# Output projection, modulation columns, RWKV entry and front reordered, and one accumulator of FFN rows with two scatter-adds of 64 rows a block

### What is the reference?

```python
mod = silu(c) @ w_ada + b_ada                      # six vectors: shift, scale, gate, twice
h = rms_norm(x) * (1.0 + sc_m) + sh_m
proj = h @ w_in
mixed = concat([rwkv7(proj), stick_breaking_attention(proj), multiscale_pool(proj)])
x = x + gt_m * (mixed @ w_out)
h = rms_norm(x) * (1.0 + sc_f) + sh_f
# 64 experts, top 6 by token; slots are padded
y = (silu(xb @ w_gate[e]) * (xb @ w_up[e])) @ w_down[e]        # a block of slots
routed = segment_sum(y * wts[:, None], slot_tok)
x = x + gt_f * (routed + swiglu_shared(h))
return rms_norm(x) * g_final
```

### What was edited?

Six places change. (1) In the front, x stands row-wise in `hT`, its transpose in the other large tensor `mixed`; the squares are summed along rows on ScalarE, and 8 columns of inverse norms are spread by small matmuls. (2) Masks are made by GpSimd in the front, and two zeroings come after the first scaling. (3) The host reorders the modulation weights, so that each product reads 128 contiguous columns. (4) RWKV's engines no longer wait together for all zeroings and masks. (5) In the output projection VectorE adds the squares, the sums of columns are small matmuls, and the transposes of rows stand between the products; the rows are saved in the router's block. (6) One accumulator of FFN rows: shared rows are added by indirect DMA, and each block's 128 rows by two indirect DMAs of 64 rows, the second after the first has landed.

```diff
-    accd = nc.dram_tensor("ffn_rows", [2 * (T + P), D], F32).ap()
-    SECOND = T + P
+    accd = nc.dram_tensor("ffn_rows", [T + P, D], F32).ap()
...
-                last = nc.tensor.matmul(out_[:, g * DK + j:g * DK + j + 1], sums[:, g, j::DK], ones[:, 0:1],
+                last = nc.tensor.matmul(out_[:, g * DK + j:g * DK + j + 1], sums[:, g, j * P:(j + 1) * P], ones[:, 0:1],
...
# front: ScalarE and TensorE
+                act.wait_ge(Sn.sem, Sn.here())
+                a(nc.scalar.activation(sq[:], xt[i], ACT.Square, accum_out=rcol[:, i:i + 1]))
...
-                a(nc.scalar.activation(sq[k], xT[:, k, :], ACT.Square), f"sq{k}")
...
-            for k in range(DK):
-                pe.wait_ge(Sn.sem, Sn.at(f"sq{k}"))
-                for h in range(NH):
-                    last = nc.tensor.matmul(bank[5 + h][:], ones[:], sq[k][:, h * HALF:(h + 1) * HALF],
-                                            start=(k == 0), stop=(k == DK - 1))
...
+                    last = nc.tensor.matmul(bank[5 + h][:, q * P:(q + 1) * P], rcol[:, i:i + 1].to_broadcast([P, P]), ident[:],
+                                            start=True, stop=True)
...
# attention: VectorE
-            nc.vector.memset(o, 0.0).then_inc(masks, 1)
-            nc.vector.memset(osq, 0.0).then_inc(masks, 1)
-            nc.vector.memset(gcols[:, 0:1], 0.0).then_inc(masks, 1)
-            nc.vector.tensor_tensor(negge[:], lt[:], ident[:], ALU.add).then_inc(masks, 1)
...
+            dve.wait_ge(xT_saved, 16)
+            dve.wait_ge(scaled, DK)
+            nc.vector.memset(o, 0.0).then_inc(zeroed, 1)
+            nc.vector.memset(osq, 0.0).then_inc(zeroed, 1)
...
# RWKV: TensorE
-            pe.wait_ge(zeroed, ZEROED)
...
                     project("k")
+                    if i == 0 and hf == 0:
+                        pe.wait_ge(zeroed, ZEROED)
...
+                    if i == 0 and hf == 0:
+                        pe.wait_ge(masked, MASKED)
...
# output projection: TensorE
+        def rows(pe, t, j):
+            pe.wait_ge(Vo.sem, Vo.at(f"x1_{2 * j + 1}"))
+            for g, b in enumerate((4, 7)):
+                if j >= 1:
+                    pe.wait_ge(So.sem, So.at(f"row{j - 1}{g}"))
+                for q in range(4):
+                    i = 4 * g + q
+                    last = nc.tensor.transpose(bank[b][:, q * P:(q + 1) * P], xT[:, j, i * P:(i + 1) * P], ident[:])
+                t(last, f"row{j}{g}")
...
+                if n == 4:
+                    rows(pe, t, 0)
+                if n % 2 and n < 2 * DK - 1:
+                    rows(pe, t, n // 2 - 1)
                 for k in KORDER:
                     last = product(n, k)
                 t(last, f"o{n}")
-                if n % 2:
-                    sums(pe, t, n // 2 - 2)
...
# router: GpSimd, at the end of the block
+            pool.wait_ge(x1_saved, 16 * TT)
+            for i in range(SH_EARLY):
+                pool.wait_ge(Sq.sem, Sq.at(f"sh{2 * i + 1}"))
+                pool.indirect_dma_start(accd, bass.IndirectOffsetOnAxis(ap=row_of[:, i:i + 1], axis=0), trows[i], None,
+                                        compute_op=ALU.add).then_inc(sh_saved, 16)
+            pool.wait_ge(sh_saved, 16 * SH_EARLY)
...
# expert loop: GpSimd
-                            pool.indirect_dma_start(accd, bass.IndirectOffsetOnAxis(ap=tok_out[q % 2][:], axis=0),
-                                                    y[q3 % 2][:], None, compute_op=ALU.add).then_inc(added, 16)
+                            pool.indirect_dma_start(accd, bass.IndirectOffsetOnAxis(ap=tok_out[q % 2][0:HB, 0:1], axis=0),
+                                                    y[q3 % 2][0:HB], None, compute_op=ALU.add).then_inc(added, 16)
+                            pool.wait_ge(added, b * 32 + 16)
+                            pool.sem_inc(passed, 1)
+                            pool.indirect_dma_start(accd, bass.IndirectOffsetOnAxis(ap=tok_out[q % 2][0:HB, 1:2], axis=0),
+                                                    y[q3 % 2][HB:P], None, compute_op=ALU.add).then_inc(added, 16)
...
-                            pool.wait_ge(added, b * 16 + 16)
+                            pool.wait_ge(added, b * 32 + 32)
                             pool.sem_inc(add_done, 1)
...
# final stage
-                sp.dma_start(acc2[:, i, :], accd[SECOND + i * P:SECOND + (i + 1) * P, :]).then_inc(a_in[i], 16)
...
-                v(nc.vector.tensor_tensor(acc[:, i, :], acc[:, i, :], acc2[:, i, :], ALU.add), f"sum{i}")
...
# host
+    ada = arrays["in_w_ada"]
+    arrays["in_w_ada"] = ada.reshape(*ada.shape[:2], 6, P, -1).transpose(0, 1, 2, 4, 3).reshape(ada.shape).copy()
```

More of the change, by code:

```diff
@@ L219, in build @@
     rstd = at_ctx(early, "rstd", [P, T])
+    negge = at_ctx(early, "sb_negle", [P, P])
+    negone = at_ctx(early, "sb_negone", [P, P])
+    cap = at_ctx(early, "sb_cap", [P, P])
+    xT = mixed[:, 0:DK, :]
     xT_saved = sem("xT_saved")
     with ExitStack() as s:
-        xT = hT
         WA = 4
@@ L226, in build @@
         cc = at_ctx(s, "cc", [P, DK])
+        sq = at_ctx(s, "fr_sq", [P, D])
+        rcol = at_ctx(s, "fr_rcol", [P, TT])
         Tn, Vn, Sn, Pn = phase("front")
@@ L230, in build @@
         c_in, b_in = sem("c_in"), sem("b_in")
-        xt = [mixT[:, i, :] for i in range(TT)]
-        sq = [mixT[:, k, :] for k in range(DK)]
+        xt = [hT[:, i, :] for i in range(TT)]
         block = s.enter_context(nc.Block())
@@ L281, in _ @@
             blocks(near_lt, lt, 16)
-            p(pl.tensor_tensor(far_lt[:], lt[:], near_lt[:], ALU.subtract), "masks")
+            p(pl.tensor_tensor(far_lt[:], lt[:], near_lt[:], ALU.subtract))
+            p(pl.tensor_tensor(negge[:], lt[:], ident[:], ALU.add))
+            p(pl.tensor_scalar(negge[:], negge[:], -1.0, None, ALU.mult))
+            p(pl.tensor_scalar(negone[:], ones[:], -1.0, None, ALU.mult))
+            p(pl.tensor_scalar(cap[:], gt[:], 3.0e38, None, ALU.mult))
+            p(pl.memset(gcols[:, 0:1], 0.0))
         @block.scalar
@@ L324, in _ @@
                     t(last, f"x{i}{n}")
-            for k in range(DK):
-                pe.wait_ge(Sn.sem, Sn.at(f"sq{k}"))
-                for h in range(NH):
-                    last = nc.tensor.matmul(bank[5 + h][:], ones[:], sq[k][:, h * HALF:(h + 1) * HALF],
-                                            start=(k == 0), stop=(k == DK - 1))
-                    if k == DK - 1:
-                        t(last, f"sum{h}")
+            pe.wait_ge(Vn.sem, Vn.at("rstd"))
+            for h in range(NH):
+                for q in range(4):
+                    i = 4 * h + q
+                    last = nc.tensor.matmul(bank[5 + h][:, q * P:(q + 1) * P], rcol[:, i:i + 1].to_broadcast([P, P]), ident[:],
+                                            start=True, stop=True)
+                t(last, f"rstd{h}")
             pe.wait_ge(Vn.sem, Vn.at(f"ada{DK - 1}"))
@@ L357, in _ @@
                 weight_rows(v, asum, wada[k % WA], k, f"ada{k}")
-            inv(0)
-            inv(1)
+                if k == 1:
+                    dve.wait_ge(Sn.sem, Sn.at("rms"))
+                    v(nc.vector.reciprocal(rcol[:], rcol[:]), "rstd")
             dve.wait_ge(b_in, 16)
@@ L392, in build @@
         g_in = sem("sb_g_in")
-        masks = sem("sb_masks")
-        cap = at_ctx(s, "sb_cap", [P, P])
+        zeroed = sem("sb_zeroed")
         steps = [(e, g, j) for g, j in NSTEP for e in range(2)]
@@ L542, in _ @@
         def _(dve):
-            nc.vector.memset(o, 0.0).then_inc(masks, 1)
-            nc.vector.memset(osq, 0.0).then_inc(masks, 1)
-            nc.vector.memset(gcols[:, 0:1], 0.0).then_inc(masks, 1)
-            nc.vector.tensor_tensor(negge[:], lt[:], ident[:], ALU.add).then_inc(masks, 1)
[L547 to L550, removed]
             for k in range(DK):
-                if k == 0:
-                    dve.wait_ge(xT_saved, 16)
-                nc.vector.scalar_tensor_tensor(out=hT[:, k, :], in0=hT[:, k, :], scalar=mod[:, SC_M, k:k + 1],
+                nc.vector.scalar_tensor_tensor(out=hT[:, k, :], in0=xT[:, k, :], scalar=mod[:, SC_M, k:k + 1],
                                                in1=rstd[:], op0=ALU.mult, op1=ALU.mult).then_inc(scaled, 1)
+            dve.wait_ge(xT_saved, 16)
+            dve.wait_ge(scaled, DK)
+            nc.vector.memset(o, 0.0).then_inc(zeroed, 1)
+            nc.vector.memset(osq, 0.0).then_inc(zeroed, 1)
+            dve.wait_ge(zeroed, 2)
             for k in range(DK - 2):
@@ L606, in _ @@
         def _(pe):
-            pe.wait_ge(masks, 7)
             with pe.Fori(0, PAIRS) as i:
@@ L927, in _ @@
             pl = nc.gpsimd
-            for n in "rkv":
-                pl.memset(u[n][:, 0:1], 0.0).then_inc(zeroed, 1)
+            for X in (Tr, Vr, Sr, Pr):
+                pl.sem_inc(X.sem, X.total())
+            for x in (last_ln, cur, u["k"][:, 0:1], u["r"][:, 0:1], u["v"][:, 0:1], E1["y1"], E1["g1"], E1["v1"]):
```

(117 more changed lines are left out.)

56 lines of the change are left out of this document (25 added, 31 removed).

### Where does the old version spend its time?

One profiled execution on the slowest core, in us unless ns is written; L12 is line 12 of the kernel. 1 busy time (PEld: TensorE's weight loads), 2 busy tenths in 40 slices (PEclk: granted clock), 3 DMA queues, 4 the chain that ended last, 5 costly groups with the idle time before them and its releaser, 6 DMA issues. The chain is left out here.

```text
span 2031.1 us, 38789 instructions
## 1 busy us (share of the span) xinstructions
PE 1860.6 (92%) x12344; PEld 924.6 (46%) x12345; DVE 795.8 (39%) x1390; ACT 849.3 (42%) x1117; POOL 374.7 (18%) x556
## 2 busy tenths in 40 slices
PE   6989898889989988989978999999999999999991
PEld 4434343356566557667633543333333333333330
DVE  6852525635446545621168512222222222222224
ACT  3352535323234333411180145555555555555553
POOL 0030302101111101110003312222222222222220
PEclk8989999979999999999989999999999999999996
DMA  9800100300010100060040378999999999999957
GB/s 383 317 25 0 31 0 0 65 0 2 3 34 3 34 2 3 2 238 7 0 179 8 135 268 288 314 336 335 340 340 338 349 361 338 340 336 329 328 155 269
DMA packets 112546, 346.96 MB, mean 171 GB/s; under 512 B 15040, under 2 KB 36928, under 8 KB 109888
## 3 DMA queue, kind: packets, MB, share of 16 engines
q1 hardware_dynamic: 91072, 282.13, 37.5%
q0 software_dynamic: 19584, 60.31, 12.5%
q10 hardware_dynamic: 1792, 3.17, 0.4%
HBM read 298.92 MB, written 57.67 MB: 176 GB/s over the span
## 5 line engine op out<-in xcount | busy, mean ns | idle before, releaser
L2091 PE MATMUL bank<-hT,ex_xT 128*64 128x512 f32 x1056 | 467.3, 595 | 1.4 <-ACT ex_xT L2148 1.4
L2093 PE MATMUL bank<-ex_wgu,ex_xT 128*64 x1056 | 467.3, 595 | 0.0
L2126 ACT ACTIVATE hT<-ex_wgu 128x2048 f32 x134 | 255.2, 1905 | 58.0 <-DVEq L2195 58.0
L2091 PEld LDWEIGHTS bank<-hT,ex_xT 128*64 128x64 f32 x1056 | 139.2, 137 | 271.5 <-issue 263.7
L2106 PE MATMUL bank<-hT,ex_hidT 128*64 128x512 f32 x536 | 244.4, 599 | 2.7 <-ACT hT L2131 2.7
L2109 PE MATMUL bank<-ex_wd,ex_hidT 128*64 x536 | 244.3, 598 | 0.0
L2208 DVE TENSOR_TENSOR ex_sig<-ex_sig,bank 128x256 f32<-128x256 f32 x66 | 27.8, 422 | 476.0 <-ACT ex_sig L2158 476.0
L2158 ACT ACTIVATE ex_sig<-bank 128x256 f32<-128x256 f32 x66 | 25.3, 383 | 309.4 <-PE bank L2093 309.4
L2093 PEld LDWEIGHTS bank<-ex_wgu,ex_xT 128*64 128x64 f32 x1056 | 139.2, 137 | 0.0
L2131 ACT ACTIVATE hT<-ex_wd 128x2048 f32 x66 | 126.0, 1909 | 0.0
L2106 PEld LDWEIGHTS bank<-hT,ex_hidT 128*64 128x64 f32 x536 | 67.9, 136 | 124.9 <-issue 117.0
(11 more groups left out here) (506 smaller groups left out, 3181.5 us busy)
## 6 DMA issues: line engine op xcount, KB each, us to landing
ex_wgu<-in_w_exp_gu SPq DMA_DIRECT2D x64, 2048.0 KB, 9.6
ex_wd<-in_w_exp_down_rows SPq DMA_DIRECT2D x64, 1024.0 KB, 10.2
ada_late<-in_w_ada SPq DMA_DIRECT2D x8, 2048.0 KB, 8.3
wada<-in_w_ada SPq DMA_DIRECT2D x8, 1024.0 KB, 10.7
ex_wgu<-ffn_rows SPq DMA_DIRECT2D x16, 512.0 KB, 9.3
h_rows<-ex_wgu SPq DMA_DIRECT2D x9, 512.0 KB, 2.9
mixed<-in_x SPq DMA_DIRECT2D x8, 512.0 KB, 7.7
x_transposed<-hT SPq DMA_DIRECT2D x1, 4096.0 KB, 17.4
```

The costliest lines, as they stand in the source:

```text
L2091: nc.tensor.matmul(bank[2 + q % 2][HB:P, :], xbT[q % 2][:, k, HB:P], b_gu[:, k * GU:(k + 1) * GU], start=(k == 0), stop=(k == DK - 1))
L2093: last = nc.tensor.matmul(bank[2 + q % 2][0:HB, :], xbT[q % 2][:, k, 0:HB], wgu[:, bass.ds(slot, 1), k, :].rearrange("p b n -> p (b n)"), ...
L2126: nc.scalar.activation(b_gu[:, h * KH * GU:(h + 1) * KH * GU], wgu[:, bass.ds(slot, 1), h * KH:(h + 1) * KH, :].rearrange("p b k n -> p (b ...
```

### How long did it take before?

| | |
|---|---|
| median of 3 runs | 2034.82 us (2034.12 to 2038.98) |
| the profiled execution | 2032.85 us, span 2031.1 us |
| TensorE matmul busy | 1860.6 us (92%) |
| VectorE, ScalarE, GpSimd busy | 39%, 42%, 18% |
| expert loop, rough | 1181 to 1989 us, 67 adds of 128 rows |
| add of 128 rows, issue to landing, 1400 to 1900 us | 7.1 / 9.1 / 10.0 us (min / median / max) |
| gather of rows, issue to landing, 1250 to 1950 us | 5.0 / 7.9 / 10.6 us |
| DMA over 1250 to 1950 us | mean 332 GB/s |
| TensorE's wait at the start of RWKV (L1006, for GpSimd's queue) | 7.0 us, once |
| mask operations of VectorE ahead of the first scaling | 47.51 to 50.16 us |

### Did it help?

The kernel now needs 8.5% more time.

The changed kernel takes 2211.59 us (median of 4 runs, 2201.67 to 2214.28) against 2036.28 us before on the same chip: ratio 1.0851, 95% interval 1.0813 to 1.0890, so 8.5% slower. The profiled execution has a span of 2212.5 us, 181.4 us more than before.

What follows compares the result with a forecast made beforehand. TensorE bounded the expert loop at 12.14 us a block; after the change, GpSimd's serial adds would, at 13.0 us. Savings outside the loop net 34 us, the loop loses 57: 2035 - 34 + 57 = 2058 us, range 1998 to 2110.

Steps and rivals of the forecast that it cites:

- The direction: Whole kernel: slower, chance 0.53, against faster 0.37 and within 0.3% 0.10.
- the 5.05 us at which the cycle would fit: Expert loop: if a half add lands within 5.05 us, TensorE's 12.14 us still holds and the kernel ends near 2001 us.
- The size of the loop's loss: Expert loop: two half adds of 5.5 us plus 2.0 make 13.0 us a block, over 12.14; 57 us more.
- The lags: Expert loop, landing to next start: 1.17 us over the turn, 0.85 us between the halves, 2.0 us a block.
- the gather that now stands in front of the next first half: Expert loop: the gather now precedes the next block's first half in the same queue; no size given.
- front and late modulation: Front products 7.77 to about 4.5 us, late products some 6 us, masks 2.6 us off VectorE's path: 12 us saved.
- entry of RWKV: Entry of RWKV: TensorE's wait of 7.0 us shrinks, 6 us saved.
- output projection: Last products to the router's first scaling: 22.4 us becomes 9, less 2 in the product loop; 14 us saved.
- final stage: End of the kernel: half the row loads and all eight additions go, 9 us saved.
- router's end: Router block: it now waits for its shared adds, 3 us lost.
- the 2 us of the product loop: Output projection: 2 us in the product loop, counted within the 14 us saved.
- The adds of the last two blocks: End of the expert loop: these adds run as four in a row, 4 us lost.

### Why was the prediction wrong?

**The main cause.** The kernel became 8.5% slower because GpSimd waits, in every block of the expert loop, for the first 64 rows to land before it starts the second 64. With the two adds back to back and no wait the kernel took 2005.9 us; with that one wait put between them it took 2197.6 us. The wait makes a cycle on GpSimd of two landings and two lags, 15.17 us on average, where TensorE needs 12.1 us a block. With only two result buffers, VectorE can be at most two blocks ahead of GpSimd, so the loop runs at GpSimd's pace. Two accumulators with one add of 128 rows, and the other changes kept, took 2005.5 us.

**The direction, and the cycle as the reason: right.** The prediction said that two adds in a row would form a cycle longer than TensorE's block, so the kernel would be slower, with savings elsewhere outweighed. The trace shows it: 454.9 us of GpSimd's idle time ended with its own add landing, and it waited for VectorE's result only twice in 67 blocks. The forecast of the direction was a narrow one, though: it gave slower a chance of 0.53, and hung on a half add of 5.5 us against the 5.05 us at which the cycle would fit. The runs bear this condition out: with most of the weight fetches left out the halves landed in 4.7 and 5.1 us (medians), the cycle fitted, and the changed kernel took 2009 us.

**The size of the loop's loss: wrong, and this step failed.** The prediction put each half at 5.5 us, somewhat over half of the 9.1 us that a whole add took under load, and had no row of a 64-row add to go by. It got 13.0 us a block and 57 us in all, and so 2058 us, with 2110 as the upper bound. Measured: medians of 8.0 us for the first half and 4.9 us for the second. The 67 landings of each half have means of 7.5 and 5.6 us, together 13.1 us, not 11.0. (GpSimd's idle time agrees for the first: 454.9 / 67 + 1.45 = 8.24 us from the first start to the second, less a lag of 0.76, is 7.5 us.) The lags, put at 2.0 us, were 2.0: 0.77 us between the halves and a mean of 1.25 us over the turn. So the mean block was 15.17 us against 12.06 before, and the stretch from the first add to the last landing grew by 208.8 us, not by the 57 us in the loop and 4 us at its end that the sum had.

**What was mis-sized in it.** Without traffic an add of 128 rows landed in 6.3 to 6.5 us and one of 64 rows in 4.4 to 4.8 us: halving the rows saves 1.7 us, and about 3 us stay. The Trainium skill, in "DMA: Bandwidth & Descriptors", section "Anatomy of one DMA", splits a GpSimd DMA into a fixed part of about 2 us and a part that goes with the bytes; this trace agrees that most of a small add is fixed, though its fixed part, which holds the 1.4 us of the start, is larger. With weight traffic the add of 128 rows took 9.1 us, 2.7 more, and the first half 8.0, 3.3 more than the 4.7 us of the kernel with few weight fetches. So the surcharge for traffic isn't halved with the rows. It falls on the halves that meet a 2 MB fetch: the 63 of 134 half adds that ran beside one for over 3 us landed in a median 8.1 us, the other 71 in 4.8. The error was to take one reduced surcharge for each half. Two halves of 5.5 us leave 1.4 us a block over two of 4.8; measured were 13.1 - 9.6 = 3.5 us. In the serial pair the fixed part counts twice and a full surcharge about once a block. The same page, in "Queues, rings and completion order", says that each DMA engine takes turns between queues a whole packet at a time; that fits a surcharge that hangs on the other queue more than on one's own rows, but no run here shows single turns.

**Which traffic.** The prediction named the gather that now stands in front of the next first half in the same queue, and put no number to it. With gathers of 16 rows in place of 128 the kernel still took 2163.8 us and the block 14.47 us, so the gathers are worth some 0.7 of the 3.1 us by which the block grew. With few weight fetches, and full gathers, the loss was gone: the weight fetches are what takes the cycle over TensorE's 12.1 us a block. In one turn a 2 MB fetch started at 1507.27 us and a first half at 1508.06 us, and 51 of the 67 first halves took over 6.5 us. That fetches and first halves mostly come together because both follow GpSimd's pace is likely, but no run shows it.

**The savings outside the loop: near in size, with one omission.** The other five parts together were worth 29.4 us (2005.5 us against 2034.9). Expected and measured, in us: front and late modulation 12 and 9.7, entry of RWKV 6 and 5.0, output projection 14 and 13.0, final stage 9 and 9.9, router's end a loss of 3 and of 1.2; together 38 and 36.4. Left out of the sum was the entry of the loop. The six adds of shared rows that replace plain writes were issued by GpSimd while weights were fetched; the last landed 18.8 us after its start, and VectorE needed its buffer. From the last shared products to the loop's first add the changed kernel takes 45.6 us against 36.6, a loss of 9 us; with the plain writes put back it took 36.7 us. So the stages outside the loop gave 27.4 us, not 38.

Two of these items were near by luck. For the output projection the prediction's terms don't add up to its 14 us: from 22.4 to 9 is 13.4 us, and the 2 us of the product loop make it 15.4 or 11.4. In fact the last stretch shrank to 12.1 us (989.40 to 1001.47), and the product loop gave 2.9 us. For the modulation the prediction took contiguous columns to bring the front's products from 7.77 to 4.5 us and to save 6 us in the late ones; they went to 6.99 us and from 15.14 to 11.56 us. With the 2.6 us of masks that makes 7.0 us; the other 2.7 of the 9.7 us came from elsewhere in front and attention. The step missed is the clock: with contiguous columns a product took 0.11 us at a granted clock of 1.00 (2.4 GHz) but 0.21 us at 0.50 (1.2 GHz), where before it took 0.24 us at either. The front's 32 products all ran at 0.50, in both kernels, and the granted clock fell from 1.00 to 0.50 while the late ones ran.

**The end of the adds.** The adds of the last two blocks, one after the other at the end of the loop, were expected to cost 4 us more, as four in place of two. From the first of these adds to the last landing they took 21.4 us (2166.81 to 2188.21) against 13.95 (1982.98 to 1996.93), 7.4 more; this is within the 208.8 us.

### What carries over to other kernels?

Splitting a transfer whose landing is waited for inside a loop doubles what doesn't go with its bytes: the start, the fixed part, and the lag to the next start. The surcharge for other traffic isn't halved either: here each part that met a large fetch paid it in full, 3.3 us. Price the pair by two landings measured at the smaller size under the loop's own traffic, and compare the whole cycle of the issuing engine, lags and all, with the period of the engine that bounds the loop. If two writers could touch the same rows, a second accumulator, which cost 10 us at the end here, can be far cheaper than a wait, which cost 192 us in the loop.

### What did the runs show of the hardware?

- Starting an indirect add took GpSimd 1.60 us for 128 rows and 1.41 to 1.45 us for 64: half the rows saved less than 0.2 us of it.
- Beside a 2 MB fetch for over 3 us, an add of 64 rows landed in a median 8.1 us (63 of them); the others took 4.8 us (71).
- Issued back to back under full weight traffic, two adds of 64 rows landed a median 7.4 and 7.5 us after their own starts, and overlapped, so the pair was done 1.75 + 7.5 = 9.25 us after the first start, like a single add of 128 rows (9.3 us in the kernel with two accumulators and one add).
- TensorE's granted clock over the loop was 1.00 when its work was unbroken and 0.93 when it had to wait for rows in most blocks. Soon after one pause of 3.2 us it was at 0.50 (1.2 GHz) for 3.4 us, and matmuls took 1.06 us each in place of 0.59. The kernel's time hardly depended on it, as another engine set the pace.
- Products of 128x1 with their 128 weight columns at a stride of 8 took 0.24 us each at both levels of the clock; with contiguous columns they took 0.11 us at 2.4 GHz and 0.21 us at 1.2 GHz. Contiguous columns saved 0.13 us a product at the higher clock and 0.02 us at the lower.
